# A decoder trunk on TensorE: fp32r products with the columns in descending order

## The edit

`product` gives all three matmuls views of the moving operand (`hi`, `lo`) and of the sums (`acc`) whose columns run from the last to the first, that is with a step of minus one element. The weights' views, the order of the matmuls and everything else stay. Sum k is still made of column k.

```diff
             wh, wl = weights or (w_hi[:, slot, :], w_lo[:, slot, :])
             wh, wl = wh[:, c * P:(c + 1) * P], wl[:, c * P:(c + 1) * P]
-            nc.tensor.matmul(acc[:], wh, hi, start=first, stop=False)
-            nc.tensor.matmul(acc[:], wh, lo, start=False, stop=False)
-            return nc.tensor.matmul(acc[:], wl, hi, start=False, stop=last)
+            acc, hi, lo = (columns[:, ::-1] for columns in (acc, hi, lo))
+            nc.tensor.matmul(acc, wh, hi, start=first, stop=False)
+            nc.tensor.matmul(acc, wh, lo, start=False, stop=False)
+            return nc.tensor.matmul(acc, wl, hi, start=False, stop=last)
```

## The computation

```python
proj = jnp.einsum('bsd,de->bse', u, w_in)                    # Mamba-2, in
jnp.einsum('bse,ed->bsd', y.astype(u.dtype), w_out)          # Mamba-2, out
h = jnp.einsum('bsd,df->bsf', u, w_up)                       # MLP, twice
jnp.einsum('bsf,fd->bsd', jax.nn.silu(gate) * up, w_down)
qkv = jnp.einsum('bsd,de->bse', u, w_qkv)                    # attention
jnp.einsum('bse,ed->bsd', out.reshape(b, s, H * ATTN_V_DIM), w_out)
```

## The kernel as it stood

| | before |
|---|---|
| median of 2 runs | 1435.88 us (1435.57 to 1436.19) |
| profiled execution, its own time | 1436.27 us |
| span of the profile | 1434.5 us |
| TensorE matmul busy | 1417.3 us (99%), 7506 instructions |
| TensorE weight load busy | 1192.6 us (83%), 7506 instructions |
| VectorE busy | 1027.8 us (72%) |
| ScalarE busy | 621.3 us (43%) |
| granted TensorE clock, mean | 0.998 of full speed |
| DMA | 142.34 MB, mean 99 GB/s |

### Its profile

One profiled execution on the slowest core, in us unless ns is written; L12 is line 12 of the kernel. 1 busy time (PEld: TensorE's weight loads), 2 busy tenths in 40 slices (PEclk: granted clock), 3 DMA queues, 4 the chain that ended last, 5 costly groups with the idle time before them and its releaser, 6 DMA issues.

```text
span 1434.5 us, 21763 instructions
## 1 busy us (share of the span) xinstructions
PE 1417.3 (99%) x7506; PEld 1192.6 (83%) x7506; DVE 1027.8 (72%) x1575; ACT 621.3 (43%) x1019; POOL 112.9 (8%) x85
## 2 busy tenths in 40 slices
PE   8999999999999999999999999999999999999997
PEld 6888888888889888888888977777798888888887
DVE  6998889899437888888623677778588888886123
ACT  6656555557334323323323446556563332323221
POOL 0000000000110000000011032321110000000111
PEclk9999999999999999999999999999999999999999
DMA  4433332432231232323233112121212222233331
GB/s 169 176 137 126 142 125 109 138 140 74 89 132 38 96 102 88 102 91 110 101 101 139 31 59 74 59 74 56 89 63 84 92 102 96 94 105 103 101 101 60
DMA packets 37445, 142.34 MB, mean 99 GB/s; under 512 B 4176, under 2 KB 6352, under 8 KB 35344
## 3 DMA queue, kind: packets, MB, share of 16 engines
q1 hardware_dynamic: 37392, 141.63, 28.8%
HBM read 139.38 MB, written 2.23 MB: 99 GB/s over the span
## 4 chain that ended last, share of the span: by engine, by line
PE 94%; DVE 3%; DMA 1%; ACT 1%; issue 1%; SPq 0%; POOL 0%; POOLq 0%; ACTq 0%
PE bank L468 20%; PE bank L470 20%; PE bank L469 20%; PE b_x L468 7%; PE b_x L470 7%; PE b_x L469 7%; PE b_norm L1647 1%; PE b_norm L489 1%; PE b_y L1080 1%; PE b_y L468 1%; PE b_y L470 1%; PE b_y L469 1%; PE b_cb L1607 1%; DVE hn_lo L823 1%; PE b_x L1092 1%; PE b_y L1597 1%
## 5 line engine op out<-in xcount | busy, mean ns | idle before, releaser
L416 ACT ACTIVATE w_hi<-raw 128x1024 fp32r<-128x1024 f32 (+1 forms) x201 | 222.9, 1109 | 406.3 <-PE bank L470 291.1
L431 DVE TENSOR_TENSOR w_lo<-raw,w_hi 128x1024 fp32r<-128x1024 f32 (+1 forms) x181 | 234.1, 1293 | 229.2 <-ACT w_hi L416 229.1
L468 PE MATMUL bank<-hn_hi,w_hi 128*128 128x512 f32 x848 | 335.9, 396 | 2.9 <-DVE hn_lo L804 1.6
L470 PE MATMUL bank<-hn_hi,w_lo 128*128 128x512 f32 x848 | 330.8, 390 | 0.0
L469 PE MATMUL bank<-hn_lo,w_hi 128*128 128x512 f32 x848 | 330.3, 389 | 0.0
L468 PEld LDWEIGHTS bank<-hn_hi,w_hi 128*128 128x128 f32 x848 | 159.3, 188 | 38.1 <-DVE w_lo L431 3.2
L470 PEld LDWEIGHTS bank<-hn_hi,w_lo 128*128 128x128 f32 x848 | 159.2, 188 | 33.9
L469 PEld LDWEIGHTS bank<-hn_lo,w_hi 128*128 128x128 f32 x848 | 159.4, 188 | 32.1
L468 PE MATMUL bank<-h_hi,w_hi 128*128 128x512 f32 (+1 forms) x352 | 127.9, 363 | 0.0
L470 PE MATMUL bank<-h_hi,w_lo 128*128 128x512 f32 (+1 forms) x352 | 127.6, 362 | 0.0
L469 PE MATMUL bank<-h_lo,w_hi 128*128 128x512 f32 (+1 forms) x352 | 127.6, 362 | 0.0
(11 more groups left out here) (326 smaller groups left out, 2476.7 us busy)
## 6 DMA issues: line engine op xcount, KB each, us to landing
raw<-w_up SPq DMA_DIRECT2D x80, 512.0 KB, 3.2
raw<-w_mix SPq DMA_DIRECT2D x48, 512.0 KB, 3.3
raw<-w_dn SPq DMA_DIRECT2D x32, 704.0 KB, 4.1
raw<-w_qkv SPq DMA_DIRECT2D x20, 512.0 KB, 3.2
acs_bc<-scratch SPq DMA_DIRECT2D x8, 1024.0 KB, 5.7
ecs_bc<-scratch SPq DMA_DIRECT2D x8, 1024.0 KB, 4.7
raw<-w_sout SPq DMA_DIRECT2D x16, 512.0 KB, 3.2
first_raw<-w_up SPq DMA_DIRECT2D x8, 512.0 KB, 6.4
```

Source lines behind the costliest of these rows:

```text
L416: nc.scalar.activation(halves_of(ph, j if own else rep, own or first and j < 4)[0], raw_of(ph, rep, first and j < 4), ACT.Copy).then_inc(h ...
L431: nc.vector.tensor_tensor(lo, raw_of(ph, rep, first), hi.bitcast(F32), ALU.subtract).then_inc(lo_made, 1)
L468: nc.tensor.matmul(acc[:], wh, hi, start=first, stop=False)
L470: return nc.tensor.matmul(acc[:], wl, hi, start=False, stop=last)
```

## On the chip

Change in run time: +2.0%.

| | before | after |
|---|---|---|
| median | 1435.88 us (1435.57 to 1436.19) | 1464.27 us (1462.46 to 1466.08) |
| ratio, 95% interval | | 1.0198 (1.0143 to 1.0253) |
| profiled execution, its own time | 1436.27 us | 1466.08 us |
| span of the profile | 1434.5 us | 1464.3 us |
| TensorE matmul busy | 1417.3 us | 1447.5 us |

A forecast was written before the change was run, and what follows sets the result against it. TensorE, almost wholly `product`'s three matmuls, was taken to bound the kernel. 0 ns times some 4,700 products of 512 columns and 1,300 of 256 left the time at 1436 us, range 1430 to 1480.

The forecast's parts named there:

- a slip of unknown size: Descending streaming in `product` might lose part of a cycle per column; over 3% of a column's time means slower than 2%.
- TensorE bounds the kernel: Last-ending chain lies on TensorE for 94%, almost all `product`'s three matmuls; no slack, every nanosecond reaches the end.
- the ascending order already ran at one column a cycle: In `product`, 256 more columns cost 0.106 us, 0.414 ns a column: one column per 2.4 GHz cycle, already full rate.
- nothing could therefore become faster: Order can only keep or break the moving operand's full rate; faster by over 2% given 0.01.
- some 13 ns that don't depend on columns: Part of each `product` matmul's start-to-start time beyond 0.414 ns a column, some 13 ns.
- the neighbour in address stays the neighbour in time, so whatever fetches words in groups finds the same groups: For `product`'s reversed operands: fetching in groups is unaffected, so 0 ns change per product.
- the sum was 0 ns a product: 0 ns times 4,700 or so products of 512 columns and 1,300 of 256; time stays at 1436 us.
- the sums could go either way without harm: Each matmul writes the same bank at step minus one, successive accumulations as far apart in time; 0 ns.
- The strongest case against the forecast: fp32r streaming or PSUM accumulation needs an ascending run: one cycle more per column, 1,135 us, about 2,570 us; slower 0.37.
- The remark beside it: A slip from descending operands in `product` need not be a full cycle per column; no size given.
- the 0.37 for slower: Chance given to the whole kernel becoming slower by over 2%.
- Its threshold: Any part of a cycle over 3% of a column's time already makes the kernel slower than 2%.

## Looking back

### Why the prediction was right in its bound and wrong in its sum

The prediction put 1436 us as likeliest in a range of 1430 to 1480, and the measured 1464.27 us lies in the range; the direction and 28 us were missed. That the range held it was luck more than working: it was left wide for a slip of unknown size, and no sum of the prediction comes out between 1436 and 2,570 us.

That TensorE bounds the kernel, so that each nanosecond of a product reaches the end, was right: 84 of the chain's 94% on TensorE were `product`'s three matmuls. The 4,728 distances between products of 512 columns grew by 6.60 ns on average, 31.2 us; those of 256 columns gave back 0.9 us; the span grew by 29.8 us. No wait and no other engine took part or hid any of it. Some 2.6 us of it (an estimate) belong to a stretch of 6.8 us at 1.2 GHz in that one execution; with the moving operand alone reversed and no such stretch in the products, the kernel grew by 27.2 us.

That the ascending order already ran at one column a cycle was right for the slope between 256 and 512 columns (0.106 us for 256 columns). That nothing could therefore become faster was not quite: the 32 cycles over the columns, which the prediction took as fixed ("some 13 ns that don't depend on columns"), are what the order moves, to 48 at 512 columns and to 28 at 256, where a product went from 120 to 118.4 ns.

The step that failed is "the neighbour in address stays the neighbour in time, so whatever fetches words in groups finds the same groups", from which the sum was 0 ns a product. The groups are indeed the same and finding them backwards inside is free, but their own order isn't. With each group of four columns (16 bytes) read backwards and the groups rising, products took 226 to 227 ns, as before the change. With the groups falling and each read forwards, they took 233 to 234 ns, as after it. The main cause of the measured outcome is this: TensorE reads the moving operand's 16-byte groups in falling order, and a product of 512 columns then takes 560 cycles of 2.4 GHz instead of 544 (233.3 ns for 226.7). With the moving operand alone reversed the kernel took 1462.8 us against 1435.59, ratio 1.0192 (1.0175 to 1.0209). With one matmul of the three reversed, only that one was longer (232.5 ns to the next start, the others 226.7 and 227.6).

The Trainium skill, in Advanced Engine Details and Errata, section Memory Cachelines, says that SBUF has lines of 16 bytes, that accesses staying in a line run at full performance, and that at least two hits on a line are needed to absorb the memory's latency. That four fp32 columns, 16 bytes, can be read backwards for nothing agrees with it in the run above; that 16 bytes are the most that can be isn't shown. By this rule the full reversal would be free too, as each line has four hits in either direction, and still the falling order of lines made a product of 512 columns 3% longer; there the measurement decides.

That the sums could go either way without harm was right: with the sums alone descending the kernel took 1435.68 us, ratio 1.0001 (0.9992 to 1.0011). The same section of the Trainium skill says that any non-contiguous pattern in PSUM slows matmuls significantly; a descending write without gaps doesn't, by this run.

The strongest case against the forecast, a full cycle more for each column and 2,570 us, had the right place (the streaming gets its full rate only from an ascending run) and the wrong size: 16 cycles a product, not 512. The remark beside it, that a slip need not be a full cycle, is what the range and the 0.37 for slower rested on; how small a slip was likely couldn't be read from the trace of the kernel before. Its threshold, 3% of a column's time for 2% of the kernel's, should have been 2.5% (28.7 us of the 1,135).

It couldn't be read there that the 226.7 ns themselves hang on the place of the weights. With the weights' tiles moved by 32 and 256 bytes (high and low part), or by 64 and 128, ascending products took 231.9 and 231.1 ns on average, and descending ones 233.3 at all three places. Most of the 6.7 ns is thus what the good placement is worth to the ascending order and didn't give to the descending one; at the other two places the reversal costs 1.4 and 2.2 ns.

What stays open is why. Less weight to read under a product (96 or 72 columns of 128) changed neither figure, so a conflict that costs for each weight column read is excluded, and, by the run with one matmul of three reversed, so is a delay ahead of the descending matmul's start on record. In the stretch at 1.2 GHz descending products of 512 columns took 427 ns, which is 512 cycles of that clock: nothing over the columns was left there, where at 2.4 GHz it was 48 cycles. No run had ascending products at 1.2 GHz to hold beside it. Distances that repeat with a period (202 and 211 ns at 448 columns descending; 116, 118, 117, 123 at 256) and the dependence of the ascending ones on the weights' place suggest that the next matmul begins at a moment that depends on the addresses of both reads. That is argued from the numbers, not shown. Three placements were tried of many.

### What to carry to other kernels

Let the moving operand of an fp32r matmul with 512 columns rise in address; where an order must be reversed, do it in the sums, or inside groups of 16 bytes: both cost nothing here. Where TensorE hardly ever waits, the distance between starts is the number to watch, since 7 ns on each of 4,700 products were 2% here while the busy share stayed at 99%. Look at the stretches' clock as well as its mean: 0.998 against 0.996 hid some 2.6 us. Keep tiles' addresses fixed when comparing two versions: moving the weights by 32 to 256 bytes alone was worth 4 to 5 ns a product.

### What the runs showed of the hardware

- An fp32r matmul of 128x128 weights and 512 ascending columns began every 544 cycles at best (226.7 ns at the full clock), one of 256 columns every 288 (120 ns): 32 cycles over the columns, with 128 weight columns as with 96 or 72 under 512 moving ones.
- The same distance depended on where the weights lie: 235.9, 228.3 and 229.1 ns after the first, second and third matmul of `product` with the high part 64 and the low part 128 bytes further.
- Descending: 512 + 48 and 448 + 48 cycles, 384 + 43, 256 + 28 on average. At 256 columns this was less than ascending (118.4 against 120 ns).
- Descending, at the granted 1.2 GHz: 512 columns in 512 cycles (427 ns).
- Descending in the sums (PSUM) cost nothing: 1.0001 (0.9992 to 1.0011) of the kernel before.
